# Projecting V of a key tile in the tile's own first steps, with the prologue sorted anew

**Trace summary.** One profiled execution on the slowest core, in us unless ns is written; L12 is line 12 of the kernel. 1 busy time (PEld: TensorE's weight loads), 2 busy tenths in 40 slices (PEclk: granted clock), 3 DMA queues, 4 the chain that ended last, 5 costly groups with the idle time before them and its releaser, 6 DMA issues.

```text
span 610.1 us, 11406 instructions; the slowest of 8 cores (602.7 to 610.1 us)
## 1 busy us (share of the span) xinstructions
PE 575.2 (94%) x4276; PEld 546.5 (90%) x4276; DVE 381.0 (62%) x668; ACT 316.7 (52%) x594; POOL 290.9 (48%) x315
## 2 busy tenths in 40 slices
PE   6999987899999997999999899998999999999995
PEld 5999976789898987899898797998999999999994
DVE  2565553485757575785766897676767676554442
ACT  5644446354445455565535674464766666544430
POOL 3137332442323243646554558573988988700000
PEclk8897898799999999999999997998999999999997
DMA  6828826433434341503203312563677656225501
GB/s 170 251 90 213 232 62 168 147 103 88 122 91 117 84 125 70 125 15 105 71 19 87 139 36 80 162 212 135 218 256 228 218 172 198 104 90 194 191 3 69
DMA packets 37190, 80.21 MB, mean 131 GB/s; under 512 B 6800, under 2 KB 15376, under 8 KB 37008
## 3 DMA queue, kind: packets, MB, share of 16 engines
q1 hardware_dynamic: 37136, 79.49, 43.7%
HBM read 68.45 MB, written 1.05 MB: 114 GB/s over the span
## 4 chain that ended last, share of the span: by engine, by line
PE 58%; issue 15%; POOL 11%; ACT 5%; DMA 5%; DVE 4%; SPq 1%; POOLq 0%; DVEq 0%; ACTq 0%
PE proj L197 8%; PE proj L199 8%; PE proj L198 8%; POOL gate L779 6%; PE turned L197 6%; PE turned L198 6%; PE turned L199 6%; PE z L197 3%; PE z L198 3%; PE z L199 3%; PE misc L1737 2%; DMA x_raw<-in_x_first 2%; PE z L1781 1%; DVE x_lo L1602 1%; PE z L1775 1%
## 5 line engine op out<-in xcount | busy, mean ns | idle before, releaser
L897 POOL TENSOR_TENSOR up_lo<-up_raw,up_hi 128x1024 fp32r<-128x1024 f32 x28 | 68.2, 2447 | 20.5 <-ACT up_hi L1170 20.3
L197 PE MATMUL proj<-x_hi,wk_hi 128*128 128x256 f32 x256 | 76.1, 297 | 1.6 <-POOL x_lo L743 1.6
L198 PE MATMUL proj<-x_lo,wk_hi 128*128 128x256 f32 x256 | 74.0, 289 | 0.0
L199 PE MATMUL proj<-x_hi,wk_lo 128*128 128x256 f32 x256 | 74.0, 289 | 0.0
L743 POOL TENSOR_TENSOR x_lo<-x_raw,x_hi 128x512 fp32r<-128x512 f32 x36 | 47.6, 1327 | 41.3 <-ACT x_hi L944 41.3
L755 POOL TENSOR_TENSOR k_tmp<-k_tmp 128x512 fp32r<-128x512 f32 x16 | 20.7, 1292 | 69.3 <-ACT k_tmp L972 69.3
L197 PEld LDWEIGHTS proj<-x_hi,wk_hi 128*128 128x128 f32 x256 | 50.7, 198 | 2.0 <-issue 1.8
L198 PEld LDWEIGHTS proj<-x_lo,wk_hi 128*128 128x128 f32 x256 | 50.8, 199 | 0.0
L199 PEld LDWEIGHTS proj<-x_hi,wk_lo 128*128 128x128 f32 x256 | 50.6, 198 | 0.0
L198 PE MATMUL turned<-g_lo,wd_hi 128*128 128x256 f32 x176 | 49.5, 282 | 0.0
L199 PE MATMUL turned<-g_hi,wd_lo 128*128 128x256 f32 x176 | 49.5, 281 | 0.0
(11 more groups left out here) (317 smaller groups left out, 1960.9 us busy)
## 6 DMA issues: line engine op xcount, KB each, us to landing
up_raw<-in_w_up SPq DMA_DIRECT2D x30, 512.0 KB, 5.0
wd_raw<-in_w_down SPq DMA_DIRECT2D x16, 704.0 KB, 5.1
w_raw<-in_w_first SPq DMA_DIRECT2D x36, 256.0 KB, 5.4
x_raw<-in_x_tiles SPq DMA_DIRECT2D x32, 256.0 KB, 2.9
k_t<-k_tmp SPq DMA_DIRECT2D x64, 128.0 KB, 2.4
x_tok<-in_x_tokens SPq DMA_DIRECT2D x14, 512.0 KB, 3.6
up_raw_more<-in_w_up SPq DMA_DIRECT2D x14, 512.0 KB, 4.7
wo_raw<-in_w_o SPq DMA_DIRECT2D x8, 512.0 KB, 3.8
```

Source lines behind the costliest of these rows:

```text
L197: pe.matmul(out, sh, mh, start=first and i == 0, stop=False)
L198: pe.matmul(out, sh, ml, start=False, stop=False)
L199: mm = pe.matmul(out, sl, mh, start=False, stop=last and i == n - 1)
L897: pool.tensor_tensor(m["up_lo"][:, i % 4], up_raw(i).rearrange("p (k f) -> p k f", k=KD), m["up_hi"][:, i % 4].bitcast(F32), ALU.subtract) ...
```

**Starting point.**

| what | value |
|---|---|
| time, median of 3 runs (lowest to highest) | 613.05 us (612.92 to 614.78) |
| the profiled execution: time; span of its slowest core | 611.85 us; 610.1 us |
| spans of the 8 cores; their granted clocks | 602.7 to 610.1 us; 0.961 to 0.974 |
| TensorE busy | 575.2 us (94%) |
| VectorE, ScalarE, GpSimd busy | 381.0, 316.7, 290.9 us |
| chain that ended last: PE, issue, POOL, ACT, DMA, DVE | 58, 15, 11, 5, 5, 4% |

**Task.**

```python
def reference(x, ...):                          # x: (1, 2048, 1024) float32
    h = rmsnorm(x, norm1_g)
    proj = h @ w_in                             # columns: u and v of the gMLP, q, k, v, pooling
    q, k, v = jnp.split(qkv.reshape(B, S, 3, 8, 64), 3, axis=2)
    y_a = chunked_sgu(a_in, ...)                # u * (W_s v + b) in chunks of 128
    y_b = stick_breaking_attention(q, k, v)     # causal, all keys before the query
    y_c = causal_pool_mixer(p_in, ...)
    y = rmsnorm_per_head(concat(y_a, y_b, y_c))
    x = x + y @ w_o
    h = rmsnorm(x, norm2_g)
    return rmsnorm(x + conv_gated_ffn(h, ...), final_g)
```

**Change tried.** All projection halves of a tile move five halves later. Of the last tile, the prologue projects K and only the first of four V halves; the other three come in the first steps of that tile's own attention. Likewise in each later tile: its first steps project the last three halves of its own V, then follow K and the first V half of the next tile, and tile 0 now has three halves in its first three steps. Where a step has one half and two sums over V, the half is cut in two and the second sum stands between the parts. In the prologue x of tile 7 is loaded, split and summed ahead of the context, K of tile 7 is projected between the two context projections, and the last weights of V and x of tile 6 are loaded among the moves of K. The rescaling factors of tile 6 are turned at step 2, not at step 1; loads and splits of later x are placed one to two steps later. The product with the same operands is made as often as before. In the core of the diff below, the parts follow in the order shared helpers, loads, GpSimd, ScalarE, VectorE, TensorE.

```diff
+BEHIND = 5
...
 def half_jobs(n):
     T, s = step_in_tile(n)
-    if not T:
+    if T is None:
         return []
-    some = [[0, 1], [2, 3], [4, 5], [6], [7]][s] if T >= HALF else [s] if s < 8 else []
-    return [(4 * (NT - T) + a // 2, a % 2) for a in some]
+    behind = [[0, 1], [2, 3], [4, 5], [6], [7]][s] if T >= HALF else [s] if s < 8 else []
+    return [divmod(8 * (NT - 1 - T) + BEHIND + i, 2) for i in behind if T or i < 8 - BEHIND]
+
+
+def x_quarters(n):
+
+    T, s = step_in_tile(n)
+    if T is None or T < 2:
+        return []
+    quarters = {2: [0, 1], 3: [2], 4: [3]} if T >= HALF else {3: [0], 4: [1], 5: [2], 6: [3]}
+    return [(T - 2, q) for q in quarters.get(s, [])]
+
+
+def place_of(X):
+
+    return {X_OWN: 0, NT - 1: 1, X_PREV: 2}.get(X, X_OWN - X)
...
-            return [proj[0], proj[1], y_acc, turned[1]][J] if J < 4 else proj[J % 2]
+            return proj[J % 2]
...
             for half in range(2):
-                load_x(X_PREV, 2 * half)
-                load_x(X_PREV, 2 * half + 1)
+                load_x(NT - 1, 2 * half)
+                load_x(NT - 1, 2 * half + 1)
                 load_w(W_CTX + 2 * half)
                 load_w(W_CTX + 2 * half + 1)
+            load_x(X_PREV, 0)
+            load_x(X_PREV, 1)
             sp.dma_start(m["inv_count"][:], io["inv_count"]).then_inc(count_loaded, 16)
-            load_x(NT - 1, 0)
-            load_x(NT - 1, 1)
+            for w in range(W_K, W_K + 4):
+                load_w(w)
             sp.wait_ge(q_split, 2)
             for odd in range(2):
                 rs, other = slice(odd * HD, (odd + 1) * HD), slice((1 - odd) * HD, (2 - odd) * HD)
                 src, dst = (m["q_t"][some].rearrange("p (j o) a t -> p o j (a t)", o=2)[:, odd].bitcast(F32) for some in (rs, other))
                 sp.dma_start(dst, src).then_inc(q_moved, 16)
-            for w in range(W_K, W_K + 4):
+            load_x(X_PREV, 2)
+            load_x(X_PREV, 3)
+            for w in range(W_K + 4, W_V + 4):
                 load_w(w)
-            load_x(NT - 1, 2)
-            load_x(NT - 1, 3)
-            for w in range(W_K + 4, W_END):
-                load_w(w)
+            move_k(0)
+            load_w(W_V + 4)
+            load_w(W_V + 5)
             sp.dma_start(m["query_at"][:], io["query_at"]).then_inc(at_loaded, 16)
             load_x(NT - 2, 0)
-            load_x(NT - 2, 1)
-            move_k(0)
-            load_x(NT - 2, 2)
             move_k(1)
-            load_x(NT - 2, 3)
+            load_w(W_V + 6)
+            load_w(W_V + 7)
+            for q in range(1, XQ):
+                load_x(NT - 2, q)
...
-                if s in (0, 1):
-                    load_x(X, s + 2)
+                if s in (0, 1) and X < NT - 3:
+                    load_x(X, s)
                 if s == 1:
                     load_tokens(X, 1)
-                if s in (2, 3) and X > 0:
-                    load_x(X - 1, s - 2)
+                for Y, q in x_quarters(n - 1):
+                    if q < 2:
+                        load_x(Y, q + 2)
...
-                low_x(X_PREV, q)
+                low_x(NT - 1, q)
+            add_windows()
+            inverse_rms(NT - 1)
+            low_x(X_PREV, 0)
+            low_x(X_PREV, 1)
+            subtract_token()
+            low_x(X_PREV, 2)
+            low_x(X_PREV, 3)
+            low_k(0)
+            inverse_rms(X_PREV)
+            low_k(1)
...
             for q in range(2):
+                high_x(NT - 1, q)
+                square_x(NT - 1, q)
+            high_w(W_CTX)
+            high_w(W_CTX + 1)
+            keep_own()
+            for q in range(2, XQ):
+                high_x(NT - 1, q)
+                square_x(NT - 1, q)
+            high_w(W_CTX + 2)
+            high_w(W_CTX + 3)
+            high_q(0)
+            high_q(1)
+            for q in range(2):
                 high_x(X_PREV, q)
                 square_x(X_PREV, q)
-            keep_own()
-            high_w(W_CTX)
-            high_w(W_CTX + 1)
-            high_q(0)
-            high_q(1)
+            for w in range(W_K, W_K + 4):
+                high_w(w)
+            keep_rms(NT - 1)
             for q in range(2, XQ):
                 high_x(X_PREV, q)
                 square_x(X_PREV, q)
-            high_w(W_CTX + 2)
-            high_w(W_CTX + 3)
-            for q in range(2):
-                high_x(NT - 1, q)
-                square_x(NT - 1, q)
-            for w in range(W_K, W_K + 4):
-                high_w(w)
-            for q in range(2, XQ):
-                high_x(NT - 1, q)
-                square_x(NT - 1, q)
-            for w in range(W_K + 4, W_V + 2):
-                high_w(w)
-            keep_rms(NT - 1)
-            for w in range(W_V + 2, W_V + 4):
+            for w in range(W_K + 4, W_V + 4):
                 high_w(w)
             high_k(0)
-            for w in range(W_V + 4, W_V + 6):
-                high_w(w)
-            high_x(NT - 2, 0)
+            high_w(W_V + 4)
+            high_w(W_V + 5)
             high_k(1)
-            for w in range(W_V + 6, W_END):
-                high_w(w)
-            for q in range(1, XQ):
+            high_w(W_V + 6)
+            high_w(W_V + 7)
+            for q in range(XQ):
                 high_x(NT - 2, q)
             act.wait_ge(taken, len(EXTRAS) + 2)
             act.activation(m["u"][:], m["u"][:], ACT.Gelu).then_inc(u_gelu, 1)
             act.activation(m["v"][:], m["v"][:], ACT.Gelu).then_inc(v_gelu, 1)
             act.wait_ge(v_gelu, 1)
             act.activation(m["v_sq"][:], m["v"][:], ACT.Square).then_inc(v_squared, 1)
-            high_v(2)
-            high_v(3)
...
-                if n == 1:
+                if n == 2:
                     keep_rms(NT - 2)
...
+            low_w(W_CTX)
+            low_w(W_CTX + 1)
+            dve.wait_ge(own_done, 1)
+            take("p", 0)
+            take("p", 1)
             for j in range(4):
                 scale_q(j)
-            low_w(W_CTX)
-            low_w(W_CTX + 1)
-            low_q(0)
-            low_q(1)
-            take("p", 0)
-            take("p", 1)
             take("u", 0)
             low_w(W_CTX + 2)
             low_w(W_CTX + 3)
+            low_q(0)
+            low_q(1)
             take("u", 1)
             dve.wait_ge(const_ready, 5)
             dve.wait_ge(const_zero, 3)
                 for e in range(2):
                     dve.tensor_copy(m["comb"][rs, e, e * HD:(e + 1) * HD], ident[rs, rs]).then_inc(comb_ready, 1)
+            mean_rms(NT - 1)
             take("v", 0)
-            mean_rms(X_PREV)
-            for w in range(W_K, W_K + 4):
-                low_w(w)
-            take("v", 1)
-            for w in range(W_K + 4, W_V):
-                low_w(w)
-            mean_rms(NT - 1)
-            low_w(W_V)
+            low_w(W_K)
             spread_rms(NT - 1)
-            for w in range(W_V + 1, W_V + 4):
+            for w in range(W_K + 1, W_V + 4):
                 low_w(w)
             scale_k(0)
+            mean_rms(X_PREV)
             low_w(W_V + 4)
             low_w(W_V + 5)
             scale_k(1)
             low_w(W_V + 6)
             low_w(W_V + 7)
+            take("v", 1)
...
-            low_v(2)
-            low_v(3)
...
-                if J in (4, 5):
-                    pe.wait_ge(k32_done, J - 3)
-                elif k_job(J - 2):
+                if k_job(J - 2):
                     pe.wait_ge(k32_done, k_job(J - 2)[1] + 1)
...
-            def project(J, half):
+            def project(J, half, start=0, stop=KD):
...
                 for k in range(KD):
                     pe.wait_ge(w_split, W_CTX + k // 2 + 1)
                     if j:
-                        pe.wait_ge(xlo_done, XQ + k // KQ + 1)
+                        pe.wait_ge(xlo_done, 2 * XQ + k // KQ + 1)
+                    elif k == 5:
+                        sum_x(NT - 1)
                     for b in range(2):
                         mm = split_products(pe, out[:, b * 256:(b + 1) * 256], [(*v_tokens(2 * j + b, k), m["wc_hi"][:, k], m["wc_lo"][:, k])],
                                             first=k == b == 0, last=k == KD - 1 and b == 1)
                 mm.then_inc(extra_done, 1)
             project_context(0)
+            xh, xl = x_high(NT - 1), x_low(NT - 1)
+
+            def project_first(ks, pairs):
+                for k in ks:
+                    pe.wait_ge(w_split, W_K + k + 1)
+                    pe.wait_ge(xlo_done, XQ + k // KQ + 1)
+                    for j in pairs:
+                        if k == 0 and j % 2 == 0:
+                            pe.wait_ge(taken, j // 2 + 1)
+                        cs = slice(j * P, (j + 1) * P)
+                        mm = split_products(pe, job_bank(j // 2)[:, j % 2 * TW:(j % 2 + 1) * TW],
+                                            [(m["wk_hi"][:, k, cs], m["wk_lo"][:, k, cs], xh[:, k], xl[:, k])],
```

(102 more changed lines are left out.)

**Effect.** The kernel now needs 16.2% more time.

The kernel after takes 712.72 us (median of 4 runs, 711.91 to 713.86) against 613.91 us for the kernel before beside it: a ratio of 1.162, 95% interval 1.158 to 1.165. The change makes the kernel slower by 99 us.

A forecast was written before the change was run, and what follows sets the result against it. The prediction took TensorE to bound almost the whole span and summed 613 - 5 (hand-over) - 3 (sums over V) - 1 (tile 0) = 604 us. It predicted 604.5 us, range 597 to 613.

The forecast's parts named there:

- TensorE bounds almost the whole span: Whole kernel: with every product kept, the change can only win what TensorE idles or runs slowly where work is rearranged.
- The hand-over from the prologue gains 5 us: Prologue to attention: moved V halves fill most of TensorE's 6.5 us of waits; 5 us counted, as first gates come little earlier.
- Cutting the single halves in two gains 3 us at the sums: Attention: sums over V wait 7.3 us for the addition before them; cutting the halves removes about half, 3 us.
- 1 us net in tile 0: Tile 0, 341 to 350 us: moved halves fill some of 2.9 us TensorE idle; V splits also load VectorE; 1 us net.
- The way to slower, 618 us: Prologue: K weights wanted before split, last V weights behind K moves; gates 10 us later give 618 us; slower overall 0.15.

**Why the prediction was wrong.**

The prediction was 604.5 us, faster by some 9 us; the kernel takes 712.7 us. **The main cause: the change puts three halves of V ahead of K of the next tile, so that K is rescaled two steps later, in the last step of a five-step tile instead of the third, and its way to the scores no longer fits before the next tile.** That way is serial, over VectorE, ScalarE, GpSimd, four moves and their landing, 7.1 us from the rescaling on; before, it had 11.3 us. The first scores of seven tiles then wait 80.4 us in all. With K one half earlier, and so rescaled one step earlier, the waits were 21.2 us and the time 1.035 of before; with K back in its old place, and the prologue still newly sorted, no score waited and the time was that of before within about a per cent.

A second cause stands in front of the first and lengthens it. Loads and the moves of K leave through one issuing queue in program order, and a move of K waits there until its piece is split. Loads of x (and of tokens) that the change left behind such a move reach ScalarE late: 6.2 us in a tile, in which the gates, VectorE's scan and the rescaling of the next K piece all stand still. With these x loads ahead of the moves the longest wait fell from 15.9 to 9.4 us and the time to 1.108 of before; with the wait for K alone taken away the time was 1.067, because ScalarE's waits stayed; with both taken away it was 1.016 instead of 1.162. The Trainium skill (DMA: Bandwidth & Descriptors, "Anatomy of one DMA — SWDGE (gpsimd) path") says that a DMA's semaphore wait is done by the issuing sequencer before dispatch, not by the DMA engines. The section is about DMAs that GpSimd issues; these are issued by SyncE, whose trace agrees: its queue waits up to 20.7 us for a split of K ahead of a move, and a load of x is issued at 185.74 us, directly after the moves of K from 183.10 us.

The waits cost more than their length. TensorE was granted a mean of 0.81 of its clock between 150 and 250 us, 1.00 before, since its clock fell to half in the waits, and was busy for 17.2 us longer over the span with as many matmuls. With all of V back in the prologue, and no wait for K, the clock there was 1.00 on all eight cores. With both causes taken away it was 1.00 on two of them, but 0.81 on four, where TensorE was busy throughout; so not every low clock came from a wait.

Step by step:

- *"TensorE bounds almost the whole span, so the change, which keeps every product, can only win what TensorE idles or runs slowly where the work is rearranged."* This is the step that failed. It holds only while the order of the work meets the deadlines of the other engines. A product moved later has an output that someone waits for, and I asked of the three moved V halves whether their inputs were there, but not what they push back. K's deadline, the next tile's first scores, was not looked up, though a difference of two rows of the trace before shows its margin: 162.55 - 151.23 us, less 7.1 us, is about 4 us, and a step with two halves takes about 7 us (the two rescalings of K lie 151.23 - 144.01 = 7.2 us apart).
- *The hand-over from the prologue gains 5 us.* Wrong in sign. The waits for rescaling factors (4.7 us) and for a weight of V (1.8 us) did go, but the halo scores waited 9.0 us for the halo queries, a projection 5.7 us for the split of V, and K's projection 4.8 us for its weights. The first gates came at 109.13 us instead of 104.60: ScalarE splits the last weights of V ahead of the last x, and waited 7.3 us for their loads, which now stand behind the moves of K; then it waited 4.7 us more for x quarters, whose loads stand behind those weights and wait for GpSimd to free their buffers. The halves of V could not fill that: the bank that K of tile 6 goes to is free only once the first V block is split, and ScalarE comes to that after the first gates. With both main causes removed some 10 us remained lost; that these are the cost of the hand-over is read from the trace and wasn't tested apart. With all of V in the prologue, in its new order, only some 3 us were lost.
- *Cutting the single halves in two gains 3 us at the sums.* Those waits fell from 7.3 to 1.1 us, but in the kernel after TensorE stands still anyway. With both causes removed they were 3.2 us on a core at full clock, so about 4 us of these waits went, where 3 us were forecast: the term was about right, though what it was worth in time wasn't measured apart.
- *1 us net in tile 0.* Too small to be read beside the rest.
- *The way to slower, 618 us.* It named the weights of K and a first gate made late by the last weights of V behind the moves of K, both of which came in part (4.8 us, and 4.5 us later). It had the moves of K hold up loads, but only in the prologue; the same thing in every tile was not seen.

**What to carry to other kernels.**

Before moving a product later, find the first reader of what is pushed back by it, write down the latest time at which it must be complete, and compare that with the length of its chain over all engines; 4 us of margin don't take two steps of delay. An issuing queue is an engine with a program order: a transfer that waits for a late result delays every load behind it, so loads that are ready go ahead. And on a kernel where TensorE is the bound, a wait in the loop can be paid once in length and once more in the clock: here 84.8 us more idle and 17.2 us more busy.

**What the runs showed of the hardware.**

TensorE's clock fell to half in waits of about 15 us and was still at half when the work began again: a mean of 0.81 between 150 and 250 us, against 1.00 in the kernel before and, on all eight cores, with V back in the prologue. Beside that, some cores stood at 0.81 while TensorE was busy without a break: with both waits gone cores 0, 1, 6 and 7 between 150 and 250 us, with spans of 629.3 to 631.9 us, while cores 2 and 3 were at 1.00 and took 609.7 and 616.6 us. So a mean of 0.81 can be two things, and rows of 2 us tell them apart.

By the ratios to the time before, the two gains nearly add up: taking the wait for K away brought 1.162 to 1.067, moving the x loads 1.108, and both together (with the token loads) 1.016, a gain of 0.146 where the single ones are 0.095 and 0.054. The kernel before was not at the same clock in each of these ratios, so the sum is rough: on cores that didn't stand at 0.81 the spans went from about 708 to about 658 and 680 us alone, and to 617 us together, 91 us where the single gains are 50 and 28.

And how steep the margin is: one projection half more or less ahead of K is the difference between 1.162 and 1.035.
